# Second pass of a hybrid decoder layer on eight cores: v and conv jobs in blocks of four

## Chip, cores and metric

One Trainium2 chip, 8 cores. Each core computes one of the 8 sequences and runs the same program; the cores exchange nothing. The metric is the device time of the slowest core, in microseconds (us), the median of several runs.

## The reference, cut to what matters

```python
# BATCH = 8, SEQ = 4096, D_MODEL = 1024, one layer; heads 8, chunks of 128 positions
h = rmsnorm(x, g_pre) * (1.0 + scale) + shift          # scale, shift, gate from c @ w_ada
p = h @ w_in                                           # 8 column blocks of 1024
# branch A: value * sigmoid(glu) -> causal depthwise conv, 31 taps -> LayerNorm -> silu -> * silu(z) -> @ w_conv_out
# branch B:
u = gelu(p_u)
v = layernorm(gelu(p_v), ln_g, ln_b)
s = einsum("hts,bcshd->bcthd", tril(w_s), v) + b_s     # mixing inside a chunk, per head
y_b = (u * s * silu(p_z)) @ w_sgu_out
merged = sigmoid(p_gA) * y_a + sigmoid(p_gB) * y_b
x = x + gate * (merged @ w_o); out = rmsnorm(x, g_final)
```

## The kernel before, in words

The program of a core has three passes. The first (to about 306 us) normalizes x, computes the conv branch's value and gate for 8 strips of 512 positions and stores the product to scratch in HBM (scr_a). The third (from about 480 us) computes the rest for 8 strips of 512 positions, with weight pieces of 1 MB streamed from scratch (load_piece, L1120) into four slots. The change is in the second pass.

**The second pass** has 8 groups g, each with 8 steps t. TensorE (PE) has three kinds of jobs here, each with one PSUM bank as output:
- v(g, t), L432: 8 matmuls of 512 columns, half t % 2 of the v projection of chunk 4g + t // 2.
- conv(g, t), L442: 6 matmuls of 256 columns, the convolution of 16 channels as banded matrices (toep) against rows of scr_a (Rb).
- mix(g, h), L334: 4 matmuls of 128 columns, the position mixing of head h for the four chunks of group g. The mixes of a group run one to two groups later, in places that mixes_at (L56) gives: for g > 1 the last two mixes of group g - 2 stand at steps 0 and 1, those of g - 1 at steps 2 to 7. Group 7 has its own places, and the mixes of group 6 end at its step 4.

pe_order (L80) writes the order of all PE jobs out by hand. From it come the bank of each job (its number modulo 8, L121) and what it waits for: the job 8 places earlier must have been read out (take, L291; freed_by, L132).

**ScalarE (ACT)**, L544 to L572, does three things in program order: at step t it reads v out with Gelu into v32 (L551), reads conv out with a bias into yR (L563, two instructions), at odd t waits until those are complete and issues the store of yR to scr_y (L570, a DMA on its own queue); at even t it ends with v_norm (L537) of the chunk before, which writes vn. v_norm waits for pool_nmr of that chunk and for pe_mix at 8 * (c // 4 - 1): vn has two buffers, so the first chunk of group g waits for mix(g - 2, 7).

**VectorE (DVE)**, L803 to L810, for each chunk: waits until both Gelu halves are out, two BATCH_NORM_STATS2, an aggregate and an add (small_stats, L648), and then the read-out of the mixes of the two steps (L796). **GpSimd (POOL)**, L1024 to L1037, for each chunk: rstd (L950), the negated mean (L1033), then one quarter of the next group's toep (L977), which waits until the conv jobs that read the old quarter are done; after a group the cast of one weight block to scratch (L966). Neither program is touched.

**SyncE (SP)** issues in order. load_R(g + 1, 0) (L1106) waits for conv(g, 3) and load_R(g + 1, 1) for conv(g, 7); conv(g, 0) and conv(g, 4) wait for them on PE (ld_R). In group 7 load_piece(0) waits for mix(6, 7) (pe_mix 56); then load_piece(1) waits for the last v job, load_y(0) (L1141) for the last four stores to scr_y to have landed; load_piece(2) and the pieces behind it are queued behind load_y(0). The third pass begins with zb on pieces 0 and 1 and u on pieces 2 and 3.

Of the kernel before, what the change touches and what calls it, by code (L numbers as in the profile page):

```python
# [9 lines left out]
AF = mybir.ActivationFunctionType  # L10
# [5 lines left out]
NB = S // PH  # L16
# [4 lines left out]
NCOL = 64  # L21
# [34 lines left out]
def mixes_at(g, t):  # L56

    o = []
    if g > 1 and t < 2:
        o.append((g - 2, 6 + t))  # L60
    if 0 < g < 7 and t > 1:
        o.append((g - 1, t - 2))
    if g == 7:
        o += [(6, h) for h in ((), (0,), (1, 2), (3, 4), (5, 6, 7), (), (), ())[t]]
    return o
# [14 lines left out]
def pe_order():  # L80

    o = [("row", 0, 0), ("row", 0, 1)] + [("tr", 0, k) for k in range(6)]
    o += [("mod", 0, 0), ("tr", 0, 6), ("tr", 0, 7)]
    for i in range(NT):
        if i == 2:
            o += [("mod", 0, 1), ("mod", 0, 2)]
        if i == 4:
            o += [("mod", 0, 3), ("mod", 0, 4)]
        if i == 0:
            o += [("gate", 0, j) for j in range(8)] + [("val", 0, j) for j in range(8)]  # L90
            o += [("tr", 1, k) for k in range(8)]
            continue
        o += [("gate", i, j) for j in range(4)] + [("val", i, j) for j in range(4)]
        o += [("gate", i, j) for j in range(4, 8)]
        for j in range(4, 8):
            if i < NT - 1:
                o += [("tr", i + 1, 2 * j - 8), ("tr", i + 1, 2 * j - 7)]
            o += [("val", i, j)]
    for g in range(8):
        for t in range(8):  # L100
            o += [("v", g, t), ("conv", g, t)]
            o += [("mix", gm, h) for gm, h in mixes_at(g, t)]
    for i in range(NT):
        o += [("zb", i, j) for j in range(4)]
        if i == 0:
            o += [("mix", 7, t) for t in range(8)]
        else:
            o += [("out", i - 1, n) for n in range(8)]
        o += [("zb", i, j) for j in range(4, 8)]
        n = stat_place(i)  # L110
        o += [("u", i, j) for j in range(8)] + [("za", i, j) for j in range(n)]
        o += [("stat", i, 0), ("stat", i, 1)] + [("za", i, j) for j in range(n, 8)]
        for j in range(8):
            o += [("gb", i, j), ("yb", i, j)]
        for j in range(8):
            o += [("ga", i, j), ("ya", i, j)]
    return o + [("out", NT - 1, n) for n in range(8)]
# [33 lines left out]
def build_nc():  # L151
# [18 lines left out]
    scr_y = nc.dram_tensor("scr_y", [D, PH, NB], BF16).ap()  # L170
# [3 lines left out]
    with ExitStack() as stk:  # L174
        sem = {n: stk.enter_context(nc.semaphore(n)) for n in SEMS}
# [9 lines left out]
        hT = at("hT", 0, [128, 8, 32, 128], BF16)  # L185
# [12 lines left out]
        v32 = [at("v32_%d" % k, (136 + 4 * k) * KB, [128, 1024], F32) for k in range(2)]  # L198
        vw = [wb[2], wb[3]]
# [3 lines left out]
        toep = [at("toep%d" % k, Z + (8 + 6 * k) * KB, [128, 24, 8, 16], BF16) for k in range(2)]  # L203
        taps = [at("taps%d" % k, Z + (20 + 3 * k) * KB, [128, 48, 16], F32) for k in range(2)]
        Rb = [at("R%d" % k, Z + 26 * KB + 4128 * k, [128, 8, NB + 2], BF16) for k in range(2)]
        acc = at("acc", Z + 26 * KB, [128, 1024], F32)
        srow = at("srow", Z + 30 * KB, [1, 1024], F32)
        yR = [at("yR%d" % k, Z + off * KB, [128, 4, NB], BF16) for k, off in enumerate((34.5, 36.5, 44.5, 46.5))]
# [25 lines left out]
        cols = at("cols", F + 8 * KB + 544, [128, NCOL + 128], F32)  # L234
# [14 lines left out]
        def bank(kind, i, n):  # L249
            return banks[BANK[(kind, i, n)]]  # L250
# [37 lines left out]
        def tensor_program(pe):  # L288
            on = Waits(pe)

            def take(kind, i, n):  # L291
                prev = PREV[(kind, i, n)]
                if prev is not None:
                    on.wait_ge(*freed_by(prev))
                return banks[BANK[(kind, i, n)]]
# [33 lines left out]
            def mix(g, h):  # L329
                b = take("mix", g, h)  # L330
                on.wait_ge("dve_wsm", 1)
                on.wait_ge("act_vn", 4 * g + 4)
                for c in range(4):
                    last = pe.matmul(b[:, c * 128:(c + 1) * 128], vn[g % 2][:, c, h * 128:(h + 1) * 128],  # L334
                                     wsTm[:, h, :], start=True, stop=True)
                last.then_inc(sem["pe_mix"], 1)
# [29 lines left out]
            b = take("mod", 0, 0)  # L366
# [6 lines left out]
            for q in range(8):  # L373
                last = pe.matmul(b[:, 2 * q:2 * q + 2], srow[0:1, q * 128:(q + 1) * 128], ones32[0:1, 0:2],
                                 start=True, stop=True)
# [24 lines left out]
            for i in range(1, NT):  # L400
                if i == 2:
                    wsflat = wsTm.ap().rearrange("p h t -> p (h t)")
                    for half in range(2):
                        b = take("mod", 0, 1 + half)
                        on.wait_ge("dve_wsm", 1)
                        pe.matmul(b[:, :], ones_bf[:, :], wsflat[:, half * 512:(half + 1) * 512],
                                  start=True, stop=True).then_inc(sem["pe_mod"], 1)
                if i == 4:
                    for half in range(2):
                        b = take("mod", 0, 3 + half)  # L410
# [13 lines left out]
                    in_proj("val", i, j, gluw[3])  # L424

            for g in range(8):
                for t in range(8):
                    c = 4 * g + t // 2
                    b = take("v", g, t)
                    on.wait_ge("ld_w%d" % (t % 2), 16)  # L430
                    for kc in range(8):
                        last = pe.matmul(b[:, :], hT[:, kc, c, :], vw[t % 2][:, kc, :],  # L432
                                         start=(kc == 0), stop=(kc == 7))
                    last.then_inc(sem["pe_v"], 1)
                    b = take("conv", g, t)
                    k = t // 4
                    on.wait_ge("ld_R%d" % k, 16 * (g + 1))
                    on.wait_ge("pool_toep", 4 * g + t // 2 + 1)
                    for gg in range(2):
                        q = 2 * (t % 4) + gg  # L440
                        for bk in range(3):
                            last = pe.matmul(b[:, gg * NB:(gg + 1) * NB],  # L442
                                             toep[k][:, 3 * q + bk, :, :], Rb[k][:, q, 2 - bk:2 - bk + NB],
                                             start=(bk == 0), stop=(bk == 2))
                    last.then_inc(sem["pe_conv"], 1)
                    for gm, h in mixes_at(g, t):
                        mix(gm, h)

            for i in range(NT):
                w = piece(i, "zb", 0)  # L450
# [14 lines left out]
                for k in range(2):  # L465
                    b = take("stat", i, k)
# [24 lines left out]
        def scalar_program(act):  # L491
            on = Waits(act)
# [44 lines left out]
            def v_norm(c):  # L537
                k = c % 2
                on.wait_ge("pool_nmr", c + 1)
                on.wait_ge("pe_mix", 8 * (c // 4 - 1))  # L540
                act.activation(out=vn[c // 4 % 2][:, c % 4, :], in_=v32[k][:, :], func=AF.Identity,
                               bias=nmr[k], scale=rstd1[k]).then_inc(sem["act_vn"], 1)

            for g in range(8):  # L544
                for t in range(8):
                    u = t // 2
                    if g == 0 and t == 0:
                        on.wait_ge("dve_gate", 2)
                    on.wait_ge("act_vn", 4 * g + u - 1)
                    on.wait_ge("pe_v", 8 * g + t + 1)  # L550
                    act.activation(out=v32[u % 2][:, (t % 2) * 512:(t % 2) * 512 + 512],  # L551
                                   in_=bank("v", g, t)[:, :], func=AF.Gelu).then_inc(sem["act_v"], 1)
                    m = 4 * g + t // 2
                    if m >= 4:
                        on.wait_ge("st_y%d" % (m % 4), 16 * (m // 4))
                    elif m < 2:
                        on.wait_ge("st_wo%d" % m, 64)
                    else:
                        on.wait_ge("dve_wo", 8)
                    on.wait_ge("pe_conv", 8 * g + t + 1)  # L560
                    for gg in range(2):
                        ch = 16 * g + 2 * t + gg
                        act.activation(out=yR[m % 4][:, 2 * (t % 2) + gg, :],  # L563
                                       in_=bank("conv", g, t)[:, gg * NB:(gg + 1) * NB], func=AF.Identity,
                                       bias=cols[:, NCOL + ch:NCOL + ch + 1],
                                       scale=1.0).then_inc(sem["act_conv"], 1)
                    if t % 2 == 1:
                        on.wait_ge("act_conv", 4 * m + 4)
                        dst = scr_y.rearrange("(g c) p n -> (c p) g n", c=8)[:, 4 * m:4 * m + 4, :]
                        act.dma_start(out=dst, in_=yR[m % 4].ap()).then_inc(sem["st_y%d" % (m % 4)], 16)  # L570
                    if t % 2 == 0 and (g > 0 or t > 0):
                        v_norm(4 * g + t // 2 - 1)  # L572
            def high_parts(i):
                on.wait_ge("act_sq", 8 * i + 8)
                for k, src in ((0, S1), (1, S2)):
# [758 lines left out]
```

## Time and profile before

| what | us |
|---|---|
| median of 3 runs | 1415.87 (1415.11 to 1582.53) |
| the profiled execution | 1411.49 |
| its span on the slowest core (core 3) | 1409.9 |
| spans of the eight cores | 1395.7 to 1409.9 |
| PE busy, of 1409.9 | 1346.3 (95%) |
| ACT busy | 570.4 (40%) |
| DVE busy | 775.8 (55%) |
| POOL busy | 352.0 (25%) |

The span is the time from the first to the last instruction on the core; the profiled execution's own time is 1.6 us more. In the profile's rows L432 is line 432 of the kernel, "out<-in" are the program's names of the tiles, PEld is PE's weight load, and ACTq, SPq and the like are an engine's issuing queue. The start of a row is in us from the span's start.

### The profile page before, as it was taken

The page shows a single profiled execution, that of the slowest core. Times are in us where ns is not written, and L with a number is a line of the kernel's source. Part 1 is how long each engine was busy: PE and PEld are TensorE (multiplying, and loading weights), DVE is VectorE, ACT ScalarE, POOL GpSimd, SP SyncE. Part 2 cuts the span into 40 slices and gives each one's busy share as a digit, 9 for nine tenths or more (in the row PEclk, how much of TensorE's full clock was granted, in tenths as well). Part 3 has the DMA queues.
Part 4 walks back from the last instruction along what each step waited for, and adds up shares of the span by engine and source line. Part 5 has one row for each costly group of instructions (what it writes and reads, how often), then busy time and mean ns, then how long its engine had stood idle before and what let it go on. Part 6 is the DMA issues. An engine that isn't in the chain of part 4 may idle for free.

```text
span 1409.9 us, 21071 instructions; the slowest of 8 cores (1395.7 to 1409.9 us)
## 1 busy us (share of the span) xinstructions
PE 1346.3 (95%) x6630; PEld 643.6 (46%) x6630; DVE 775.8 (55%) x1294; ACT 570.4 (40%) x895; POOL 352.0 (25%) x321
## 2 busy tenths in 40 slices
PE   4999999999999978999999999999999999999996
PEld 1445545545655533444444444444444444444442
DVE  5357544424555556277368357448538638726735
ACT  0345434436777535135134324424423523513520
POOL 0413100007666222032032013112203203203202
PEclk9999999999999989999999999999999999999998
DMA  9989988536778873376457358357456447636652
GB/s 295 321 277 191 192 166 187 141 100 153 145 162 166 166 246 119 123 242 219 163 193 255 145 198 266 138 209 249 147 192 238 160 162 237 226 122 236 212 186 83
DMA packets 109404, 268.99 MB, mean 191 GB/s; under 512 B 6000, under 2 KB 73968, under 8 KB 91888
## 3 DMA queue, kind: packets, MB, share of 16 engines
q1 hardware_dynamic: 75760, 242.48, 50.8%
q0 software_dynamic: 16640, 16.78, 10.3%
q10 hardware_dynamic: 16896, 8.39, 2.1%
q8 instruction: 56, 0.92, 0.3%
q14 instruction: 52, 0.43, 0.1%
HBM read 248.75 MB, written 50.33 MB: 212 GB/s over the span
## 4 chain that ended last, share of the span: by engine, by line
PE 74%; DMA 9%; DVE 8%; issue 4%; ACT 2%; POOL 2%; SPq 0%; DVEq 0%; POOLq 0%; ACTq 0%
PE ps L313 41%; PE ps L320 8%; PE ps L345 7%; PE ps L432 6%; PE ps L480 5%; DMA sb_R<-scr_a 3%; DVE sb_t32b L906 3%; DMA scr_a<-sb_aTs 2%; PE ps L442 2%; PE ps L390 2%; PE ps L305 2%; DMA sb_ada<-w_ada 2%; DVE sb_rstdB L899 2%; POOL sb_t32a L1052 2%; DMA sb_wb<-scr_w 1%
## 5 line engine op out<-in xcount | busy, mean ns | idle before, releaser
L313 PE MATMUL ps<-sb_hT,sb_wb 128*128 128x512 bf16 x2560 | 580.5, 381 | 17.7 <-DMA sb_wb<-scr_w 9.1
L313 PEld LDWEIGHTS ps<-sb_hT,sb_wb 128*128 128x128 bf16 x2560 | 250.4, 98 | 325.1 <-issue 28.7
L313 PE MATMUL ps<-sb_hT,sb_glu_all 128*128 128x512 bf16 x896 | 199.8, 381 | 0.3 <-ACT sb_hT L497 0.3
L1045 POOL TENSOR_TENSOR sb_S<-sb_S,sb_sq 128x512 f32<-128x512 f32 x56 | 73.9, 1319 | 469.3 <-ACT sb_sq L591 466.1
L950 POOL TENSOR_TENSOR sb_small<-sb_small 128x1 f32<-128x1 f32 x96 | 67.2, 700 | 350.4 <-DVE sb_small L658 245.6
L313 PEld LDWEIGHTS ps<-sb_hT,sb_glu_all 128*128 128x128 bf16 x896 | 88.0, 98 | 102.0 <-issue 3.2
L1052 POOL TENSOR_TENSOR sb_t32a<-sb_ys,sb_meanB 128x512 f32<-128x512 bf16 x64 | 79.3, 1249 | 197.6 <-DVE sb_rstdB L899 169.9
L928 DVE TENSOR_TENSOR sb_mbt<-ps,sb_sg 128x512 bf16<-128x512 f32 x64 | 44.3, 692 | 142.5 <-PE ps L320 142.5
L432 PE MATMUL ps<-sb_wb,sb_hT 128*128 128x512 bf16 x512 | 121.0, 379 | 0.0
L480 PE MATMUL ps<-sb_s,sb_wb 128*128 128x512 bf16 x512 | 120.9, 379 | 0.0
L320 PE MATMUL ps<-sb_ys,sb_wb 128*128 128x512 bf16 x512 | 120.9, 379 | 0.0
L345 PE MATMUL ps<-sb_wb,sb_ms 128*128 128x512 bf16 x512 | 111.8, 379 | 1.6 <-DVE sb_ms L932 1.6
L631 ACT ACTIVATE sb_sg<-ps 128x512 bf16<-128x512 f32 x64 | 38.2, 597 | 182.8 <-PE ps L313 182.8
L729 DVE TENSOR_TENSOR sb_aTs<-ps,sb_sg 128x512 bf16<-128x512 f32 x60 | 40.5, 689 | 111.7 <-PE ps L313 84.2
L906 DVE TENSOR_TENSOR sb_t32b<-sb_t32a,sb_rstdB 128x512 f32<-128x512 f32 x64 | 88.6, 1395 | 11.7 <-POOL sb_t32a L1052 11.7
L922 DVE TENSOR_TENSOR sb_ms<-ps,sb_sg 128x512 bf16<-128x512 f32 x64 | 42.1, 688 | 91.2 <-PE ps L480 79.4
L977 POOL TENSOR_TENSOR sb_toep<-sb_cst,sb_taps 128x1536 bf16<-128x1536 f32 x32 | 90.7, 2838 | 0.1
L817 DVE TENSOR_TENSOR sb_s<-sb_s,sb_sg 128x512 bf16<-128x512 bf16 x128 | 54.3, 451 | 52.4 <-ACT sb_sg L602 41.4
L345 PEld LDWEIGHTS ps<-sb_wb,sb_ms 128*128 128x128 bf16 x512 | 50.1, 98 | 62.3 <-issue 2.1
L621 ACT ACTIVATE sb_ys<-sb_t32b,sb_cols 128x512 bf16<-128x512 f32 x64 | 51.9, 810 | 64.8 <-DVE sb_t32b L906 64.8
L320 PEld LDWEIGHTS ps<-sb_ys,sb_wb 128*128 128x128 bf16 x512 | 50.1, 98 | 60.4
L480 PEld LDWEIGHTS ps<-sb_s,sb_wb 128*128 128x128 bf16 x512 | 50.0, 98 | 60.5 <-issue 0.3
(102 smaller groups left out, 1413.6 us busy)
## 6 DMA issues: line engine op xcount, KB each, us to landing
sb_wb<-scr_w SPq DMA_DIRECT2D x128, 1024.0 KB, 6.7
sb_xn<-x SPq DMA_DIRECT2D x32, 512.0 KB, 17.6
sb_xf<-x SPq DMA_DIRECT2D x32, 512.0 KB, 9.8
out<-sb_xf SPq DMA_DIRECT2D x32, 512.0 KB, 3.7
scr_w<-w_in POOLq DMA_DIRECT2D x10, 1024.0 KB, 22.1
sb_ada<-w_ada SPq DMA_DIRECT2D x8, 1024.0 KB, 19.9
scr_a<-sb_aTs SPq DMA_DIRECT2D x16, 512.0 KB, 12.5
sb_R<-scr_a SPq DMA_DIRECT2D x16, 512.0 KB, 6.5
```

The lines of the kernel that those rows point to most:

```text
L313: last = pe.matmul(b[:, :], w[:, kc, (n % 4) * 128:(n % 4) * 128 + 128], h_strip(i, kc), start=(kc == 0), stop=(kc == 7))
L320: last = pe.matmul(b[:, :], w[:, kc, (n % 4) * 128:(n % 4) * 128 + 128], rhs[:, kc, :], start=(kc == 0), stop=(kc == 7))
L345: last = pe.matmul(b[:, :], ms[:, kc, u * 128:(u + 1) * 128], w[:, kc, :], start=(kc == 0), stop=(kc == 7))
L432: last = pe.matmul(b[:, :], hT[:, kc, c, :], vw[t % 2][:, kc, :], start=(kc == 0), stop=(kc == 7))
L480: last = pe.matmul(b[:, :], w[:, kc, (j % 4) * 128:(j % 4) * 128 + 128], s_strip(i, kc), start=(kc == 0), stop=(kc == 7))
L621: act.activation(out=ys[:, j, :], in_=t32b[j % 2][:, :], func=AF.Silu, bias=col(C_CLB, j), scale=col(C_CLG, j)).then_inc(sem["act_ysilu"], 1)
L817: dve.tensor_tensor(out=s_strip(i, j), in0=s_strip(i, j), in1=chunks(sg[j % 4][:, :]), op=ALU.mult).then_inc(sem[name], 1)
L906: dve.tensor_tensor(out=t32b[j % 2][:, :], in0=t32a[j % 2][:, :], in1=rstdB[:, :], op=ALU.mult).then_inc(sem["dve_lnmul"], 1)
L950: pool.tensor_tensor(out=rstd1[k][:, :], in0=tmp1[k][:, :], in1=neghalf[:, 0:1], op=ALU.pow).then_inc(sem["pool_rstd"], 1)
L977: pool.tensor_tensor(out=toep[k][:, sl, :, :], in0=E8.unsqueeze(1).unsqueeze(3).to_broadcast([128, 12, 8, 16]), in1=taps[j % 2][:, 12 * q: ...
L1045: pool.tensor_tensor(out=S2[:, :], in0=S2[:, :], in1=sq[j % 2][:, :], op=ALU.add).then_inc(sem["pool_s2"], 1)
L1052: pool.tensor_tensor(out=t32a[j % 2][:, :], in0=ys[:, j, :], in1=meanB[:, :], op=ALU.subtract).then_inc(sem["pool_sub"], 1)
```

## The change

In pe_order, in PE's program and in ACT's program a group becomes two halves. In each half the four v jobs (t = 4 half to 4 half + 3) come first and then the four conv jobs, each followed by the mixes of its step. On ACT the four v read-outs come first, with v_norm of the chunk before right behind the read-out of an even t, and then the four conv read-outs with the two stores. Banks and bank waits follow from the new order. DVE, POOL and SP stay as they were.

```diff
     for g in range(8):
-        for t in range(8):
-            o += [("v", g, t), ("conv", g, t)]
-            o += [("mix", gm, h) for gm, h in mixes_at(g, t)]
+        for half in range(2):
+            o += [("v", g, t) for t in range(4 * half, 4 * half + 4)]
+            for t in range(4 * half, 4 * half + 4):
+                o += [("conv", g, t)] + [("mix", gm, h) for gm, h in mixes_at(g, t)]
...
             for g in range(8):
-                for t in range(8):
-                    c = 4 * g + t // 2
-                    b = take("v", g, t)
...
+                for half in range(2):
+                    for t in range(4 * half, 4 * half + 4):
+                        c = 4 * g + t // 2
+                        b = take("v", g, t)
...
+                        last.then_inc(sem["pe_v"], 1)
+                    for t in range(4 * half, 4 * half + 4):
+                        b = take("conv", g, t)
+                        on.wait_ge("ld_R%d" % half, 16 * (g + 1))
+                        on.wait_ge("pool_toep", 4 * g + t // 2 + 1)
...
+                        last.then_inc(sem["pe_conv"], 1)
+                        for gm, h in mixes_at(g, t):
+                            mix(gm, h)
...
             for g in range(8):
-                for t in range(8):
...
-                    if t % 2 == 0 and (g > 0 or t > 0):
-                        v_norm(4 * g + t // 2 - 1)
+                for half in range(2):
+                    for t in range(4 * half, 4 * half + 4):
+                        v_out(g, t)
+                        if t % 2 == 0 and (g > 0 or t > 0):
+                            v_norm(4 * g + t // 2 - 1)
+                    for t in range(4 * half, 4 * half + 4):
+                        conv_out(g, t)
```

v_out and conv_out are new functions that hold the old lines L546 to L552 and L553 to L570, with the same waits and the same instructions.

## Rows read from the trace of the kernel before

**Rows 1.** Cores: span and mean granted PE clock.
```profile
core 3: 1409.9 us, clock 0.984
...
core 7: 1406.4 us, clock 0.986
```

**Rows 2.** Windows, the whole second pass, core 3: busy time of each engine.
```profile
306.40:481.30 174.90, 166.08 (x1121) 99.83 (x1119) 90.69 (x183) 126.01 (x224) 108.04 (x97) 1.00 0.74 154
```

**Rows 3.** Waits of PE, 290 to 500 us, core 3, then core 7: total, times, longest.
```profile
PE ps L442 <- DMA sb_R<-scr_a: 7.3, 3, 3.2
...
PE ps L442 <- DMA sb_R<-scr_a: 2.7, 1, 2.7
```

**Rows 4.** Timeline of PE, one step of group 3: start, duration, engine, line.
```profile
385.72 1.89 PE L432 MATMUL ps<-sb_wb,sb_hT 128*128 128x512 bf16 x8
...
387.44 0.82 PE L442 MATMUL ps<-sb_R,sb_toep 128*128 128x256 bf16 x6
...
388.10 0.39 PE L334 MATMUL ps<-sb_wsTm,sb_vn 128*128 128x128 bf16 x4
388.32 1.89 PE L432 MATMUL ps<-sb_wb,sb_hT 128*128 128x512 bf16 x8
```

**Rows 5.** Timeline of PE, ACT and POOL at the end of group 0.
```profile
324.61 1.24 ACT L541 ACTIVATE sb_vn<-sb_v,sb_small 128x1024 bf16<-128x1024 f32 x1 [0.39 <-POOL sb_small L1033]
...
325.50 1.89 PE L432 MATMUL ps<-sb_wb,sb_hT 128*128 128x512 bf16 x8
...
325.75 0.58 ACT L551 ACTIVATE sb_v<-ps 128x512 f32<-128x512 f32 x1
326.23 0.83 ACT L563 ACTIVATE sb_yR<-ps,sb_cols 128x256 bf16<-128x256 f32 x2
...
327.13 0.37 ACTq L570 DMA_DIRECT2D scr_y<-sb_yR  x1
...
327.66 0.60 ACT L551 ACTIVATE sb_v<-ps 128x512 f32<-128x512 f32 x1 [0.60 <-PE ps L432]
...
329.22 0.27 POOL L1033 TENSOR_SCALAR sb_small<-sb_small 128x1 f32<-128x1 f32 x1 [0.17 <-POOL sb_small L950]
...
329.58 1.24 ACT L541 ACTIVATE sb_vn<-sb_v,sb_small 128x1024 bf16<-128x1024 f32 x1 [0.59 <-POOL sb_small L1033]
```

**Rows 6.** Timeline of ACT, group 4: conv read-out and v_norm back to back.
```profile
396.19 0.84 ACT L563 ACTIVATE sb_yR<-ps,sb_cols 128x256 bf16<-128x256 f32 x2 [2.68 <-PE ps L442]
396.92 1.24 ACT L541 ACTIVATE sb_vn<-sb_v,sb_small 128x1024 bf16<-128x1024 f32 x1
```

**Rows 7.** Line L1113, the 16 loads of R: time from issue to landing.
```profile
DMA to landing us min/median/max: 4.1/6.5/15.2
```

**Rows 8.** The chain that ended last, from the last store to the third pass.
```profile
481.16 6.91 DMA scr_y<-sb_yR
488.67 15.90 DMA sb_wb<-scr_w
504.95 21.32 PE ps L313 x88
```

**Rows 9.** Timeline at the end of the second pass, core 3.
```profile
473.09 6.84 SPq L1139 DMA_DIRECT2D sb_wb<-scr_w  x2
...
481.16 0.37 ACTq L570 DMA_DIRECT2D scr_y<-sb_yR  x1
...
481.33 1.02 PE L313 MATMUL ps<-sb_hT,sb_wb 128*128 128x512 bf16 x4 [1.23 <-DMA sb_wb<-scr_w]
...
504.95 15.28 PE L313 MATMUL ps<-sb_hT,sb_wb 128*128 128x512 bf16 x60 [7.86 <-DMA sb_wb<-scr_w]
```

**Rows 10.** Windows, core 3, the last from core 7; third number from the end: PE clock.
```profile
350.00:352.00 2.00, 1.04 (x11) 0.93 (x12) 0.00 (x0) 0.13 (x1) 2.00 (x1) 1.00 0.62 185
...
506.00:510.00 4.00, 4.00 (x12) 1.44 (x11) 2.20 (x4) 1.38 (x2) 0.00 (x0) 0.58 0.97 386
...
350.00:370.00 20.00, 20.00 (x131) 11.78 (x129) 9.06 (x19) 14.64 (x26) 11.95 (x11) 0.92 0.74 140
```

More of the change, by code:

```diff
@@ L426, in tensor_program @@
             for g in range(8):
-                for t in range(8):
-                    c = 4 * g + t // 2
-                    b = take("v", g, t)
[L430 to L447, printed above, removed]
+                for half in range(2):
+                    for t in range(4 * half, 4 * half + 4):
+                        c = 4 * g + t // 2
+                        b = take("v", g, t)
+                        on.wait_ge("ld_w%d" % (t % 2), 16)
+                        for kc in range(8):
+                            last = pe.matmul(b[:, :], hT[:, kc, c, :], vw[t % 2][:, kc, :],
+                                             start=(kc == 0), stop=(kc == 7))
+                        last.then_inc(sem["pe_v"], 1)
[3 more added lines that the diff above has]
+                        on.wait_ge("pool_toep", 4 * g + t // 2 + 1)
+                        for gg in range(2):
+                            q = 2 * (t % 4) + gg
+                            for bk in range(3):
+                                last = pe.matmul(b[:, gg * NB:(gg + 1) * NB],
+                                                 toep[half][:, 3 * q + bk, :, :], Rb[half][:, q, 2 - bk:2 - bk + NB],
+                                                 start=(bk == 0), stop=(bk == 2))
+                        last.then_inc(sem["pe_conv"], 1)
+                        for gm, h in mixes_at(g, t):
+                            mix(gm, h)
@@ L542, in v_norm @@
                                bias=nmr[k], scale=rstd1[k]).then_inc(sem["act_vn"], 1)
-            for g in range(8):
-                for t in range(8):
[L546 to L570, printed above, removed]
-                    if t % 2 == 0 and (g > 0 or t > 0):
-                        v_norm(4 * g + t // 2 - 1)
@@ new lines, in v_out, with conv_out @@
+            def v_out(g, t):
+                u = t // 2
+                if g == 0 and t == 0:
+                    on.wait_ge("dve_gate", 2)
+                on.wait_ge("act_vn", 4 * g + u - 1)
+                on.wait_ge("pe_v", 8 * g + t + 1)
+                act.activation(out=v32[u % 2][:, (t % 2) * 512:(t % 2) * 512 + 512],
+                               in_=bank("v", g, t)[:, :], func=AF.Gelu).then_inc(sem["act_v"], 1)
+            def conv_out(g, t):
+                m = 4 * g + t // 2
+                if m >= 4:
+                    on.wait_ge("st_y%d" % (m % 4), 16 * (m // 4))
+                elif m < 2:
+                    on.wait_ge("st_wo%d" % m, 64)
+                else:
+                    on.wait_ge("dve_wo", 8)
+                on.wait_ge("pe_conv", 8 * g + t + 1)
+                for gg in range(2):
+                    ch = 16 * g + 2 * t + gg
+                    act.activation(out=yR[m % 4][:, 2 * (t % 2) + gg, :],
+                                   in_=bank("conv", g, t)[:, gg * NB:(gg + 1) * NB], func=AF.Identity,
+                                   bias=cols[:, NCOL + ch:NCOL + ch + 1],
+                                   scale=1.0).then_inc(sem["act_conv"], 1)
+                if t % 2 == 1:
+                    on.wait_ge("act_conv", 4 * m + 4)
+                    dst = scr_y.rearrange("(g c) p n -> (c p) g n", c=8)[:, 4 * m:4 * m + 4, :]
+                    act.dma_start(out=dst, in_=yR[m % 4].ap()).then_inc(sem["st_y%d" % (m % 4)], 16)
```

## The prediction

> **What bounds the kernel now.** I read the cores first: they differ by more than any step below, and core 3 sets the time with 1409.9 us, core 7 is next with 1406.4 [rows 1]. Then the windows of the second pass: PE is busy 166.08 of 174.90 us at full clock, ACT 126.01 [rows 2]. Then PE's waits in that stretch: on core 3 it stands three times, 7.3 us in all, before a conv job for a load of R; on core 7 once, 2.7 us [rows 3]. The reader should see that the pass is PE's, but for this wait, and that the slowest core is the one with the longest wait. Last I read the timelines of ACT and its neighbours, since the change reorders ACT too. A step of PE is 1.72 us of v, 0.66 of conv and 0.22 of mix, from start to start [rows 4]. Today ACT has a conv read-out to do while the statistics of a chunk are worked out, and so that latency rarely holds up PE.
>
> **The change part by part.**
>
> *The wait for R goes.* A load of R for the next group's first half is issued after conv(g, 3), in the middle of a group, before and after. Today it is wanted after half a group and one v job: 10.4 + 1.7 = 12.1 us. Landing takes 4.1 to 15.2 us [rows 7]; the longest leaves 15.2 - 12.1 = 3.1, which is the 3.2 in [rows 3]. With four v jobs ahead it is wanted after 10.4 + 4 x 1.72 = 17.3 us, more than the longest. I take the wait as gone: 7.3 us on core 3, 2.7 on core 7. Toep gets the same extra time, and the stores to yR's four buffers come as far apart as before; both cost nothing.
>
> *PE's own work.* The same jobs with the same matmuls: 4 x 1.72 + 4 x (0.66 + 0.22) = 10.4 us for half a group. No term.
>
> *ACT's order makes a loop.* Follow half a group on ACT from the start of its second v read-out, the one that completes a chunk. Every duration is a start-to-start distance in the rows.
> - From that start to v_norm of the chunk, through DVE's statistics and POOL's two small operations: 325.75 to 329.58 = 3.83 us; POOL's last one starts at 329.22 and lasts 0.27, so ACT does wait for it [rows 5]. The third v read-out lies inside.
> - v_norm to the next v read-out: 324.61 to 325.75 = 1.14. That v read-out to a conv read-out: 325.75 to 326.23 = 0.48 [rows 5].
> - Four conv read-outs. Without a store one takes 396.19 to 396.92 = 0.73 [rows 6]. With a store: ACT waits until both instructions are complete (0.90 after the start), issues for 0.37, and the next instruction starts at 327.66, 1.43 after 326.23 [rows 5]. PE's output had been complete at 325.50 + 1.89 = 327.39, so the issue and not PE held it. Two of each: 4.32.
> - The next half's first v read-out 0.48, then v_norm of the chunk before 1.14, then the second v read-out, and the loop is closed.
>
> Sum: 3.83 + 1.14 + 0.48 + 4.32 + 0.48 + 1.14 = 11.4 us a half, against PE's 10.4. ACT is busy for much of it, but cannot work ahead: nothing stands between the third v read-out and v_norm.
>
> *Why PE cannot run ahead of it.* Half a group is 12 jobs and there are 8 banks: v(g, 4) takes the bank of conv(g, 0), and the next v(g + 1, 0) that of conv(g, 4). So PE starts the next half about 0.9 us after the half's first conv read-out starts, and goes at the loop's pace. In group 0, without mixes, PE needs only 9.5 us a half, yet the read-outs already go at 11.4.
>
> *A second new wait.* v_norm of a group's first chunk waits for mix(g - 2, 7), which now stands behind four v and two conv jobs, at 4 x 1.72 + 2 x 0.66 + 0.22 + 0.39 = 8.8 us into the group. On ACT's clock that is the moment at which the 3.83 us are over too (0.90 + 8.8 = 9.7 against 4.32 + 0.48 + 1.14 + 3.83 = 9.8 after the first conv read-out of the half before). It costs nothing as long as the loop is that slow, and becomes a bound if it is not (first rival). Queued behind the waiting v_norm are the fourth v read-out and all four conv read-outs, and so PE's banks.
>
> *The end of the pass.* PE's first v starts at 306.4; ACT's second v read-out starts at about 310.2 (1.89 + 1.89 us of jobs). Fifteen loops: 310.2 + 15 x 11.4 = 481.2. From there to the last store's issue: 3.83 + 1.14 + 0.48 + 0.73 + 1.43 + 0.73 + 0.90 = 9.2, so 490.4 where it is 481.16 now [rows 9]: 9.3 us later on core 3, with its waits already gone. Core 7 gives up only 2.7 of waits: 9.3 + 7.3 - 2.7 = 13.9 us later.
>
> *Into the third pass.* The chain goes from the last store (6.91 us to land) over load_y(0) to piece 2 (15.90 us) and to u at 504.95 [rows 8]. All of this hangs on the last store, and moves with it. Piece 0 comes closer to the end: its load starts at mix(6, 7), 473.09 now, with 8.2 us to the first zb matmul at 481.33 [rows 9], and behind mix(6, 7) only three conv jobs are left (2 us) where three v and three conv jobs (7.1 us) stood. PE then waits some 6 us for piece 0. But it waits 7.86 us before u today [rows 9], and u still hangs on the store: the new wait takes from the old one. Its cost is bounded by nothing below and, if pieces 0 and 1 asked for together slow each other by a whole piece, by 8.2 - 7.9 + 6 = some 6 us above. I take nothing. A gain comes with it: today u starts at half clock after the long wait, 0.58 in the window 506 to 510 [rows 10], and the 88 matmuls from 504.95 take 21.32 us where 88 x 1.72 / 8 = 18.9 would do [rows 8]. The low clock should now fall on zb, which has slack before u: 2.3 us gained.
>
> *Sum.* Core 7: 1406.4 + 13.9 - 2.3 = 1418.0; core 3: 1409.9 + 9.3 - 2.3 = 1416.9. The slowest core becomes core 7, 8.1 us above the 1409.9 of now. The profiled execution took 1411.49, so 1419.6 of its own time. The median of the runs is 1415.87, 4.4 above the profiled execution; I put the same 8.1 on it: **1424.0 us**, 0.6% slower. If those 4.4 are more waiting for R, they go too, and 1419.6 is the median; this is inside the range.
>
> Of the issue of a DMA the rows say 0.37 us, and 0.53 until ACT goes on, beside landing times of microseconds. The Trainium skill, DMA: Bandwidth & Descriptors, section "Issuing engines are not separate DMA queues", calls the sequencer's time to start a DMA usually small relative to the DMA. Taken at nothing it would shorten the loop to 10.4 us and lead to the first rival; the rows decide against it here.
>
> **The rivals.**
>
> *First, the loop is short enough, and only the mixing wait is new.* If ACT overlaps more than I count (the issue of a store beside the next read-out, two times 0.53 a half), the loop is 10.4 us like PE's. Then v_norm of a first chunk is bound by the mix: 8.8 us, then 1.14 + 0.48 + 0.9 = 11.4 us until v(g, 4) may start, where PE would be there after 10.4: 1.0 us for each of groups 2 to 7, 6 us. Core 3: -7.3 + 6 - 2.3 = -3.6, 1406.3; core 7: -2.7 + 6 - 2.3 = +1.0, 1407.4. The slowest is 2.5 below 1409.9, so 1413.4: not slower. For it: ACT's busy share of 72% of the pass [rows 2]. Against it: the 0.53 stand in [rows 5]. It decides where the loop falls below 10.4 + 0.5.
> The Trainium skill, Perfetto Trace Analysis, section "Identifying the Most-Contended Engine", says to take the engine with the highest occupancy as the bottleneck. By that rule PE stays the bound and the order of ACT is free; its time would be that of this rival or below.
>
> *Second, PE's clock.* PE would stand about 1 us in each half. On core 3 the clock stayed at 1.00 after a wait of 3.2 us, but on core 7 the 20 us behind its one wait have 0.92, 1.6 us lost [rows 10]. If every half lost 1.6 us, PE would need 12.0 a half against 11.4: 0.6 x 14 = 8.4 us more, 1432.4. Against it: the mean clock over the pass, with three waits, is 1.00 [rows 2].
>
> *Third, the DMA queue at the end of the pass.* Pieces 0 and 1 together delay each other and the last store; up to the 6 us above, 1430.0. For it: DMA engines are busy 0.97 of the time around 506 us [rows 10]. Against it: both pieces are asked for earlier before the last store than piece 1 is now.
>
> **How the numbers follow.** Forecast 0.66, first rival 0.17, second 0.06, third 0.11. The range reaches from a little below the first rival's 1413.4 to a little above the second's 1432.4, some us either way for the spread of runs: 1411 to 1434. All four cases lie within 2% (28 us), which is about what a measurement of this kernel can tell from no change; faster by over 2% would need more than all waits of the pass, and I give it 0.01; slower by over 2% needs the second and third together and more, 0.03.
>
> **What would show it.** Right: no wait of L442 for R on any core; the last store's issue near 490 on core 3; ACT idle before L541 for POOL's L1033 once in each half, some 2 to 3 us each; PE idle before L432 or L442 for ACT's L563 or L551, about 1 us a half, 15 us in all; conv read-outs with a store 1.43 apart from the next; a wait of some 6 us before zb's first matmul and a shorter one before u. Wrong: the last store near 476 to 480 (first rival); a PE clock below 1.00 in the pass (second); u starting more than 24 us after the last store (third); or read-outs of v waiting for PE in mid-pass, as now.

## The result and the profile after

The changed kernel takes 1430.14 us (median of four runs, 1429.56 to 1430.67); against the kernel before the ratio is 1.0103, 95% interval 1.0079 to 1.0128: slower by 1.0%, some 14.6 us. The forecast was 8.1 us more. Every ratio in this document leaves out disturbed executions (one die at a lower clock, or over 1.5% above the kernel's fastest); of the kernel before two were left here, 1415.11 and 1415.87. In a second set, on another chip, the ratio was 1.0066 (1.0038 to 1.0094).

The cores of the profiled execution of the changed kernel (1430.21 us; its slowest core is core 6), where [rows 1] stood before:

```profile
core 3: 1428.3 us, clock 0.985
core 4: 1428.3 us, clock 0.983
core 5: 1421.6 us, clock 0.986
core 6: 1428.6 us, clock 0.985
core 7: 1423.0 us, clock 0.988
```

To see where the time went, cut each core's span at four events that the views of single lines give: the first v matmul, the issue of the last store to scr_y, the first matmul of the LayerNorm sums (L468 before, L470 after; it stands behind u and three za jobs), and the end. Mean of the eight cores, and the slowest core, in us:

| stretch | before, mean | after, mean | before, core 3 | after, core 6 |
|---|---|---|---|---|
| start to first v | 303.5 | 306.5 | 306.4 | 311.0 |
| first v to last store | 169.6 | 186.5 | 174.8 | 188.2 |
| last store to LayerNorm sums | 45.0 | 45.4 | 44.9 | 45.9 |
| from there to the end | 883.6 | 883.8 | 883.8 | 883.5 |

The second pass is 16.9 us longer on the mean. It was 167.0 to 174.8 us before, by how long a core waited for R, and is 184.8 to 188.2 now with no such wait on any core. The first pass is 4.6 us later on the slowest core; it holds no edit, and a later experiment shows how much it varies without one.

ACT of core 6 over one half and the start of the next (timeline). It answers to [rows 5] and [rows 6]:

```profile
374.95 1.07 ACT L552 ACTIVATE sb_v<-ps 128x512 f32<-128x512 f32 x2
378.80 1.24 ACT L543 ACTIVATE sb_vn<-sb_v,sb_small 128x1024 bf16<-128x1024 f32 x1 [2.77 <-POOL sb_small L1044]
379.94 0.58 ACT L552 ACTIVATE sb_v<-ps 128x512 f32<-128x512 f32 x1
380.42 1.56 ACT L566 ACTIVATE sb_yR<-ps,sb_cols 128x256 bf16<-128x256 f32 x4
382.06 0.37 ACTq L573 DMA_DIRECT2D scr_y<-sb_yR  x1
382.58 1.57 ACT L566 ACTIVATE sb_yR<-ps,sb_cols 128x256 bf16<-128x256 f32 x4 [0.60 <-ACT sb_yR L566]
384.23 0.37 ACTq L573 DMA_DIRECT2D scr_y<-sb_yR  x1
384.75 0.60 ACT L552 ACTIVATE sb_v<-ps 128x512 f32<-128x512 f32 x1 [0.60 <-ACT sb_yR L566]
385.24 1.23 ACT L543 ACTIVATE sb_vn<-sb_v,sb_small 128x1024 bf16<-128x1024 f32 x1
386.38 1.07 ACT L552 ACTIVATE sb_v<-ps 128x512 f32<-128x512 f32 x2
390.32 1.24 ACT L543 ACTIVATE sb_vn<-sb_v,sb_small 128x1024 bf16<-128x1024 f32 x1 [2.87 <-PE ps L335]
```

Read it as a loop: from 374.95 to 386.38 are 11.43 us. ACT stands 2.77 us for POOL's last statistic, 0.60 twice behind a store, and in this half not at all for PE's v. In the half that begins a group it waits for the mix instead (L335), and v_norm comes 3.94 instead of 3.85 us after the second v read-out.

PE of the same half, timeline:

```profile
379.51 0.82 PE L444 MATMUL ps<-sb_R,sb_toep 128*128 128x256 bf16 x6
380.66 0.38 PE L335 MATMUL ps<-sb_wsTm,sb_vn 128*128 128x128 bf16 x4 [0.33 <-ACT sb_v L552]
381.39 7.07 PE L434 MATMUL ps<-sb_wb,sb_hT 128*128 128x512 bf16 x32 [0.35 <-ACT sb_yR L566]
```

PE's last mix waits for the bank of the fourth v job, and the next v job for that of the first conv job. The next such v start is 392.91, 11.5 us on.

Waits in the stretch 290 to 520 us, core 6, against PE's waits in [rows 3]; first the awaiting engine, then the releaser, total, times and longest:

```profile
ACT sb_vn L543 <- POOL sb_small L1044: 26.7, 10, 2.9
...
ACT sb_vn L543 <- PE ps L335: 17.2, 6, 2.9
...
ACT sb_yR L566 <- ACT sb_yR L566: 9.0, 15, 0.6
...
PE ps L335 <- ACT sb_v L552: 7.7, 12, 2.8
ACT sb_v L552 <- PE ps L434: 7.4, 10, 1.1
...
PE ps L434 <- ACT sb_yR L566: 3.8, 11, 0.3
...
PE ps L434 <- ACT sb_v L552: 2.4, 1, 2.4
```

PE's waits for R have become waits for ACT, 7.7 + 3.8 + 2.4 = 13.9 us, where some 15 were forecast; ACT's own are 26.7 for the statistics, 17.2 for the mix and 9.0 behind the stores, and only 7.4 for PE's v.

The end of the pass, timeline and then the chain, against [rows 8] and [rows 9]:

```profile
494.58 0.84 SPq L1150 DMA_DIRECT2D sb_wb<-scr_w  x2
...
499.21 0.37 ACTq L573 DMA_DIRECT2D scr_y<-sb_yR  x1
...
499.35 0.87 POOL L977 DMA_DIRECT2D scr_w<-w_conv_out  x1 [0.28 <-issue]
...
500.95 8.45 PE L314 MATMUL ps<-sb_hT,sb_wb 128*128 128x512 bf16 x32 [4.53 <-DMA sb_wb<-scr_w]
...
524.62 20.64 PE L314 MATMUL ps<-sb_hT,sb_wb 128*128 128x512 bf16 x88 [6.53 <-DMA sb_wb<-scr_w]
```

```profile
499.21 13.13 DMA scr_y<-sb_yR
512.94 11.44 DMA sb_wb<-scr_w
```

Both weight pieces are now asked for 4.6 us before the last store. POOL issues its last cast, 1 MB written to scratch, 0.1 us after that store, where it was 2.6 us in the kernel before (core 3, timeline):

```profile
483.79 0.87 POOL L966 DMA_DIRECT2D scr_w<-w_conv_out  x1 [0.28 <-issue]
```

The store takes 13.13 us to land where it took 6.91. Which of the two, the pieces or the cast, delays it is a question for the experiments. PE waits 4.53 us before zb and 6.53 before u, and both then start at low clock: zb's 32 matmuls take 8.45 us, where a full-clock block of 32 in the pass takes 7.07; the 88 of u and three za jobs take 20.64.

### The profile page after: what moved, and what is told of

Its sections match the earlier page's. It is cut to its first block, busy times and chain, and to the rows that moved or that the text cites. A ratio compares the mean times of both kernels' runs of the same rounds, so it can differ in the third digit from the quotient of the medians.

```text
span 1428.6 us, 21071 instructions; the slowest of 8 cores (1413.9 to 1428.6 us)
## 1 busy us (share of the span) xinstructions
PE 1352.9 (95%) x6630; PEld 645.2 (45%) x6630; DVE 780.8 (55%) x1294; ACT 564.2 (39%) x895; POOL 354.9 (25%) x321
## 4 chain that ended last, share of the span: by engine, by line
PE 64%; DVE 12%; DMA 7%; issue 6%; ACT 5%; SPq 3%; POOL 2%; DVEq 0%; ACTq 0%; POOLq 0%
PE ps L314 37%; PE ps L321 8%; PE ps L346 6%; PE ps L434 6%; PE ps L482 5%; DMA scr_a<-sb_aTs 2%; DVE sb_t32b L917 2%; DMA sb_gate_f<-w_in 2%; DVE sb_rstdB L910 1%; DVE sb_small L660 1%; DMA sb_gateb<-b_gate_row 1%; POOL sb_t32a L1063 1%; PE ps L306 1%; DVE sb_small L661 1%; ACT sb_yR L566 1%
## 5 line engine op out<-in xcount | busy, mean ns | idle before, releaser
L1056 POOL TENSOR_TENSOR sb_S<-sb_S,sb_sq 128x512 f32<-128x512 f32 x56 | 79.1, 1412 | 475.8 <-ACT sb_sq L602 472.4
L1063 POOL TENSOR_TENSOR sb_t32a<-sb_ys,sb_meanB 128x512 f32<-128x512 bf16 x64 | 79.4, 1250 | 193.7 <-DVE sb_rstdB L910 166.1
L434 PE MATMUL ps<-sb_wb,sb_hT 128*128 128x512 bf16 x512 | 114.9, 383 | 6.3 <-ACT sb_yR L566 3.8
L434 PEld LDWEIGHTS ps<-sb_wb,sb_hT 128*128 128x128 bf16 x512 | 49.6, 98 | 66.3 <-issue 10.5
## 6 DMA issues: line engine op xcount, KB each, us to landing
scr_a<-sb_aTs SPq DMA_DIRECT2D x16, 512.0 KB, 12.1
```

What stands on the lines that cost most here:

```text
L1056: pool.tensor_tensor(out=S2[:, :], in0=S2[:, :], in1=sq[j % 2][:, :], op=ALU.add).then_inc(sem["pool_s2"], 1)
L1063: pool.tensor_tensor(out=t32a[j % 2][:, :], in0=ys[:, j, :], in1=meanB[:, :], op=ALU.subtract).then_inc(sem["pool_sub"], 1)
```

## The experiments

Each is the changed kernel with one edit, where nothing else is said; "pass" is the distance from the first v matmul to the issue of the last store. They ran on three other chips; each ratio is to the kernel before on the same chip.

**v_norm behind the second conv read-out.**

```diff
-                        if t % 2 == 0 and (g > 0 or t > 0):
+                        if t % 4 == 0 and (g > 0 or t > 0):
                             v_norm(4 * g + t // 2 - 1)
                     for t in range(4 * half, 4 * half + 4):
                         conv_out(g, t)
+                        if t % 4 == 1:
+                            v_norm(4 * g + t // 2)
```

> Edit of the changed kernel: ACT does v_norm of the half's first chunk after its second conv read-out instead of before the fourth v read-out; all else as changed. Theory (a loop of 11.4 us through ACT, DVE and POOL sets the pace of the second pass): the 3.83 us of statistics now lie beside v and conv read-outs, ACT's work of half a group is 8.5 us against PE's 10.4, PE sets the pace: from the first v job to the last store's issue 167 to 169 us on every core (188 with the change), no wait for R, time about 1410 (20 below the changed kernel, ratio to before 0.995). Rival (blocks of four cost PE by themselves, through banks and mixing): that distance stays above 180 us and the time above 1422.

The pass is 167.9 to 168.2 us on all eight cores, with no wait for R: PE's own pace. ACT of its slowest core (timeline):

```profile
385.60 0.60 ACT L552 ACTIVATE sb_v<-ps 128x512 f32<-128x512 f32 x1 [1.13 <-PE ps L434]
386.26 1.72 ACT L566 ACTIVATE sb_yR<-ps,sb_cols 128x256 bf16<-128x256 f32 x4
388.06 0.37 ACTq L573 DMA_DIRECT2D scr_y<-sb_yR  x1
388.58 1.24 ACT L543 ACTIVATE sb_vn<-sb_v,sb_small 128x1024 bf16<-128x1024 f32 x1 [0.60 <-PE ps L335]
```

ACT waits for PE's v again, and the statistics pass beside the conv read-outs. The ratio to before is 0.9974 (0.994 to 1.0008): 18.4 us of the pass gone by one moved instruction. The same jobs in the same blocks cost PE nothing by themselves, so the rival falls. It is not clearly faster than the kernel before, although all waits for R are gone: on the mean of the cores the pass is only 1.5 us shorter than before (169.6 on the first chip), and the stretch from the last store to the LayerNorm sums is 46.8 us where it was 45.0.

**The two old mixes ahead of the conv jobs.** They stand behind v(g, 0) and v(g, 1), on PE and in its order:

```diff
-            o += [("v", g, t) for t in range(4 * half, 4 * half + 4)]
             for t in range(4 * half, 4 * half + 4):
-                o += [("conv", g, t)] + [("mix", gm, h) for gm, h in mixes_at(g, t)]
+                o += [("v", g, t)] + [("mix", gm, h) for gm, h in mixes_at(g, t) if gm == g - 2]
+            for t in range(4 * half, 4 * half + 4):
+                o += [("conv", g, t)] + [("mix", gm, h) for gm, h in mixes_at(g, t) if gm != g - 2]
```

> Edit of the changed kernel: the two mixes of group g - 2 stand behind v(g, 0) and v(g, 1) instead of behind conv(g, 0) and conv(g, 1), so v_norm of a group's first chunk no longer waits for a conv job. Theory of the loop: the wait for mixing ended at about the moment at which the statistics were ready, so little changes: 186 to 188 us from first v to last store, time 1428 to 1430. Rival (the wait for mixing is what slows the pass, 1.0 us in each of six groups): 182 us, time 1424.

185.0 to 187.2 us, mean 185.7 where the changed kernel has 186.5. Its time, 1435.15 and 1439.13 us in two executions, has no interval and decides nothing; the pass does, and the 182 us of the rival did not come. The wait for the mix was one that stands beside another: taken away, the statistics end the same wait.

**The stores of a half issued in the next half**, after its third v read-out, where ACT waits anyway (the last two in place):

```diff
+                        if t % 4 == 2 and (g > 0 or t > 4):
+                            y_store(4 * g + t // 2 - 3)
+                            y_store(4 * g + t // 2 - 2)
```

> Edit of the changed kernel: the two stores of a half are issued in the next half, after its third v read-out, where ACT waits for the statistics anyway (the last two where they were). Theory of the loop: 1.4 us leave it (two times 1.43 - 0.73), it falls to 10.0 below PE's 10.4, and the wait for the mixing takes over in groups 2 to 7 (6 us): 175 to 177 us from first v to last store, time about 1418. Rival (the issue of a store costs ACT nothing, the loop is something else): no change, 188 us and 1430.

Six cores have 175.6 to 178.2, as expected; cores 6 and 7 have 183.0 and 185.5. There ACT waits for a store to land before it may write yR again, a wait that the edit made, since the store starts half a group later, and PE waits once for R, 1.7 and 1.8 us (core 7, timeline):

```profile
399.79 0.47 ACT L566 ACTIVATE sb_yR<-ps,sb_cols 128x256 bf16<-128x256 f32 x1 [3.40 <-DMA scr_y<-sb_yR]
```

Time: ratio 1.0017 (0.9974 to 1.006). On the six cores the pass fell by about 10 us, so the issue of the stores was a term of the loop. Its whole share can't be read off, as the mix became the bound.

**Piece 1 asked for only after the last conv read-out** (one wait more on SP, act_conv at 128, ahead of load_piece(1)).

> Edit of the changed kernel: SP asks for weight piece 1 only once ACT has read out the last conv job (it was asked for together with piece 0, before the last store). Theory (the last store landed in 13 us instead of 7 because two pieces were ahead of it in the DMA engines): the last store lands in 7 to 9 us, u starts 21 to 23 us after its issue (25.4 on core 6 of the changed kernel), time 2 to 3 us lower, 1427.5. Rival (the DMA engines are full either way): the store lands sooner but load_y and piece 2 later by as much, no change.

The last store lands in 8.5 us on the mean (3.1 to 11.4) instead of 10.9, but u starts 26.4 us after its issue where the changed kernel has 24.5: not sooner, but 1.9 later. My theory of this piece falls. The rival has the direction; that piece 1 is now in the way of load_y and piece 2 is how I explain it, and no run takes it apart. Ratio 1.0071 (1.0023 to 1.0119).

**The kernel before and the changed kernel, both profiled on one chip.**

> The kernel before, unchanged, profiled on the chip of this set: what the first pass, the second pass and the stretch behind it take on each core here. If the first pass differs by chip and run and not by kernel, its first v job starts some 8 us later than on the first chip (310 to 316 us, as in the four experiments before), with 167 to 175 us from first v to last store and 23 to 25 from there to u. Rival (the change lengthens the first pass too): first v at 300 to 306.

> The changed kernel, unchanged, profiled on the chip of this set: 185 to 188 us from first v to last store on every core, whenever the pass begins; first v job as late as in the kernel before here. Ratio to before 1.01.

The first v matmul is at 305.9 to 318.1 us before (mean 312.9) and at 303.0 to 318.7 after (mean 310.7): the first pass varies by core, run and chip. Between the kernels it differs by 2.9 us one way on the first chip and by 2.2 the other way here, so no effect of the change on it is seen. The pass is 167.0 to 175.0 before (R waits of 0 to 6.2) and 184.8 to 187.9 after. The kernel before has a ratio of 1.0011 (0.9963 to 1.0059) to itself, its runs lie between 1417 and 1449; the changed kernel 1.0066, as said.

**Blocks of two** on PE and ACT.

```diff
-        for half in range(2):
-            o += [("v", g, t) for t in range(4 * half, 4 * half + 4)]
+        for half in range(4):
+            o += [("v", g, t) for t in range(2 * half, 2 * half + 2)]
```

> One size changed: blocks of two (two v jobs, two conv jobs with their mixing) on PE and ACT. Theory of the loop: a block of two has one statistics latency of 3.83 us, of which two conv read-outs (0.73 + 1.43) and a v read-out (0.48) cover 2.6, and then v_norm 1.14: 5.0 us for a block against PE's 5.2, so PE sets the pace. R is wanted 10.4 + 3.4 = 13.8 us after its load is asked for, so a wait of at most 1.4 stays where landing takes 15.2. From first v to last store 167 to 170 us; time between the kernel with v_norm moved and 3 us above it. Rival (blocks as such cost PE, each block a bank wait): more than 180 us.

Four cores have 166.1 to 170.1, so PE sets the pace there and not the loop. The other four have 177.9 to 186.1, with 9.9 to 15.4 us of waits for R; without these waits they too are at 168.0 to 170.7, so the rival falls on all eight (core 1, waits of PE):

```profile
PE ps L444 <- DMA sb_R<-scr_a: 15.4, 3, 7.4
```

The loads of R landed after up to 22.0 us there and not 15.2. This profile is of an execution that lies high among the kernel's (1437.0; the lowest 1415.5), so these long waits are not put down to the blocks of two; the ratio is 0.9961 (0.9916 to 1.0007). The loop's rule for the size held. My bound for R did not: 15.2 us was the longest of one core in one execution, and the profile of the next experiment has a load of 20.1.

**v_norm moved, and the last cast in the third pass.** In group 7 POOL issues no cast; it comes after the first strip's LayerNorm.

```diff
-                cast()
+                if g < 7:
+                    cast()
...
+                if i == 0:
+                    cast()
```

> The changed kernel with v_norm behind the second conv read-out (as in the first experiment), and with POOL's last cast of a weight block issued after the first strip's LayerNorm in the third pass instead of at the end of the second. Theory (the stretch from last store to u is set by the bytes that the DMA engines move in it): the cast's 1 MB written and 2 MB read leave the stretch, last store to u falls from 25.8 us on the mean of the cores to 20 to 23, time 3 to 5 us below the kernel with v_norm moved alone. Rival (the stretch is a chain of latencies, store, load_y, piece 2): less than 1 us lower.

From last store to LayerNorm sums 38.6 us on the mean instead of 46.8, with u right behind zb and at full clock (core 3, timeline; the mixes stand at 497.78, between the two zb blocks):

```profile
488.45 9.49 PE L314 MATMUL ps<-sb_hT,sb_wb 128*128 128x512 bf16 x32 [5.50 <-DMA sb_wb<-scr_w]
...
499.56 26.06 PE L314 MATMUL ps<-sb_hT,sb_wb 128*128 128x512 bf16 x120
```

Median 1411.23 us, ratio 0.9869 (0.9822 to 0.9916): faster than both kernels, and by more than I expected. What the cast costs in its new place is small: from the LayerNorm sums to the end it is 884.7 us on the mean, with v_norm moved alone 883.7.

**The cast alone**, in the changed kernel and in the kernel before.

> The changed kernel with POOL's last cast issued in the third pass and nothing else. Theory (two separate costs, the loop in the pass and the bytes behind it): the pass stays at 185 to 188 us from first v to last store, the stretch from last store to u falls from 24.8 to 20 to 22 on the mean of the cores, and u starts at full clock (88 matmuls in 19 us instead of 21); time 5 to 7 us below the changed kernel. Rival (the cast only helps where v_norm is moved): less than 2 us.

> The kernel before with POOL's last cast issued in the third pass and nothing else. Theory: the wait for R stays (0 to 7 us, 167 to 175 us from first v to last store), last store to u falls from 23.8 to 18 to 20, u at full clock: ratio to before 0.995 to 0.997. Rival (that saving needs the blocks of four): no change.

In the changed kernel the pass stays at 185.2 to 188.6 and the stretch behind it falls to 37.8 us; ratio 0.999 (0.9952 to 1.0029), with 1.0066 to 1.0103 without the edit. In the kernel before it is 36.6 us, with 45.0 and 44.8 in the two profiles without the edit; ratio 0.9883 (0.9817 to 0.9949). So the two costs are separate. The ratios fell by more than the some 8 us of the stretch, 0.6%, explain (I had expected 0.995 to 0.997 in the kernel before); no other stretch of the traces became shorter with the cast, and the intervals are wide. With the cast gone from there the last store of the changed kernel lands in 5.2 to 7.6 us on all eight cores, though both pieces are asked for as early as before: it is the cast that the slow landing of 13.13 us needs, and not the pieces alone. The chain of the kernel before with the late cast, core 3:

```profile
491.97 7.20 DMA scr_y<-sb_yR
499.77 9.77 DMA sb_wb<-scr_w
509.78 19.15 PE ps L313 x88
```

Piece 2 takes 9.77 us instead of 15.90, and u's 88 matmuls 19.15 instead of 21.32 [rows 8].

**Both, and the mixes of group 6 in the first half of group 7**: `((), (0, 1), (2, 3, 4), (5, 6, 7), (), (), (), ())` in mixes_at.

> Blocks of four with v_norm moved, the last cast late, and the mixes of group 6 all in the first half of group 7 (steps 1 to 3), so that weight piece 0 is asked for 8 us sooner. Theory (with the cast gone PE's wait of 3 to 6 us before zb, and the low clock behind it, are what is left before u): zb starts without a wait and at full clock, u starts 2 to 5 us sooner, time 2 to 4 us below the kernel with both edits. Rival (u then waits for piece 2 behind load_y): the wait moves from zb to u, less than 1 us.

The stretch is 35.0 us on the mean, 3.5 less than without, but 32.0 to 40.3 by core; one core still waits 7.4 us for a piece. Its two lowest runs are 1407.61 and 1410.07; there is no interval, so whether it beats 1411.23 stays open.

## Why the prediction was right or wrong

The sign was right, and so was the loop that sets the pace of the pass. The size was too small: 8.1 us against 14.6 (11 to 18 by the interval). Two steps failed, the gain on the way into the third pass and the first pass taken as fixed on each core, and one term was sized too small, the pass. On the slowest core, in us:

| stretch | the sum, core 7 | measured, core 6 |
|---|---|---|
| start to first v | 304.9 | 311.0 |
| first v to last store | 185.4 | 188.2 |
| last store to LayerNorm sums | 44.0 | 45.9 |
| from there to the end | 883.7 | 883.5 |
| span | 1418.0 | 1428.6 |

The means of the eight cores tell the size of the miss without the first pass: forecast 184.0 - 169.6 - 2.3 = 12.1 us more, measured 16.9 + 0.4 = 17.3, with 2.5 of the miss in the pass and 2.7 in the stretch. By its steps:

- **The wait for R goes**: yes, in both profiles. The slack behind it was thinner than I put it: with v_norm moved and the cast late, one core waited 2.7 us for R in spite of the blocks of four, as a load took 20.1 us to land where I had 17.3 to spare.
- **The loop of 11.4 us**: 11.43 on core 6 in a half that opens no group. Moving v_norm out of it brought the pass to PE's pace, and moving the stores took some 10 us on six cores; two terms of the sum are tested by this.
- **The mixing wait costs nothing**: right to 0.1 to 0.2 us a group, as the edit of the mixes shows (186.5 and 186.8 us against 185.7, over six groups).
- **First v to last store 184.0 us** (490.4 - 306.4): 186.5 on the mean, 188.2 on core 6. (For core 7 the sum adds 13.9 to its 171.5, a pass of 185.4, though the same loop would give 184.0 there too.) Fifteen loops take 172.0 to 172.1 us where nothing disturbs them, for 171.0 in the sum.

  Two things were left out. At the start DVE may not begin the statistics before the first pass's last stores to scr_a have landed. Alternating jobs hid that; now it is on the loop, and on core 6 the first v_norm comes some 5.1 us after the second v read-out, 1.3 more than in the loop (DVE's row in the timeline below). And in one half PE ran at low clock. On core 6, after waits of 2.45 and 2.78 us for ACT, 32 v matmuls took 8.75 us instead of 7.07 (windows of core 6, PE clock third from the end). This is the second rival, once in the pass and not in each half. In the two profiles of the changed kernel the first thing lengthens the loop on seven of sixteen cores, the second on seven, and the three with neither have 184.8 to 185.2. DVE's row, and then the windows:

```profile
316.80 0.70 DVE L660 BATCH_NORM_STATS2 sb_small<-sb_v 128x6 f32<-128x512 f32 x1 [4.82 <-DMA scr_a<-sb_aTs]
```

```profile
357.00:361.00 4.00, 4.00 (x12) 1.49 (x11) 2.07 (x5) 2.69 (x7) 2.77 (x3) 0.57 0.34 100
361.00:366.00 5.00, 5.00 (x27) 2.55 (x26) 1.65 (x4) 2.15 (x3) 2.42 (x4) 1.00 0.71 149
```

- **Into the third pass, a gain of 2.3 us**: this step failed. I let the new wait before zb take from the old one before u, and counted the clock as won. The new wait came, 3.4 to 6.2 us on the first chip, and the old one shrank, from 7.0 to 9.0 us to 3.1 to 6.5; but it did not go, and u started at low clock again: from there to the LayerNorm sums 21.0 us on the mean where it was 21.1. Of the 2.3 us hardly anything was won, and u starts 0.6 us later after the last store (24.5 instead of 23.8), which lands later, load_y and piece 2 with it. The stretch became 0.4 us longer on the first chip and 1.2 on the second (44.8 to 46.0).

  What stands in the way there is the cast: without its bytes u follows zb at full clock in the changed kernel, starts some 6 us sooner, and the sums come 8 us sooner. That asking for both pieces early delays the stretch is not borne out: with piece 1 asked for later u did not start sooner, and with the cast gone and both pieces early the store landed in 5.2 to 7.6 us.

  That the measured 1430.14 is all but the 1430.0 of the third rival is chance. Nor could its sign, u more than 24 us after the last store, tell it from today: four cores of the kernel before had 24.1 to 24.5.
- **The slowest core**: I took each core's first pass as fixed, and this failed too. It varies by some 15 us between cores and runs, and the core with the longest sum sets the time. On these two profiles that was 4.6 us of the 18.7 between the spans; no run shows it to be of the change.

The first rival needed the issue of stores to be free on ACT; the 0.60 in the rows after speak against it. By the Trainium skill, Perfetto Trace Analysis, section "Identifying the Most-Contended Engine", the most contended engine is the one with the highest occupancy, though TensorE's headroom is to be judged by other figures than its busy share. That would have been PE, with 95% of the pass before. It is still the busiest in the changed kernel, with 91% on core 6, and the pace is set by ACT's order, with ACT busy 64% (window of the pass; PE is the first busy time, ACT the fourth):

```profile
311.00:499.20 188.20, 171.12 (x1121) 99.77 (x1119) 93.05 (x185) 119.85 (x224) 109.37 (x99) 0.99 0.65 142
```

The Trainium skill, DMA: Bandwidth & Descriptors, section "Issuing engines are not separate DMA queues", has the issue of a DMA small beside its transfer; that is so here too (0.37 us against the 13.13 of the last store), and two issues a half, 0.60 us each until ACT goes on, still make up more than the 1.0 us by which the loop exceeds PE.

## What to carry to other kernels

When jobs are put in larger blocks, follow each in-order engine around one block and add up what can't be overlapped: a latency that another kind of job used to cover comes to the surface, however low the engine's busy share. Then look for one instruction to move, here v_norm, before giving up the blocks. And read off what else moves bytes in the stretch that ends on a load: the late cast took 8 us from the stretch, and the waits for R that the change was about were 2.2 us on the mean of the cores and 7.3 at most.

## What the runs showed of the hardware

In the changed kernel the last store of 256 KB landed in 5.6 to 9.2 us on the core of each pair (0 and 1, 2 and 3, and so on) that issued it first, counted from each core's own start, and in 11.8 to 16.7 us on the one that issued it later, in all eight pairs of the two profiles. In the kernel before it was 6.4 to 7.7 us on every core. In the changed kernel with the last cast moved out of the stretch it was 5.2 to 7.6 us on every core, first or later. So the slow landing on the later core needs a cast in the stretch. Whether it is the cast of the other core of the pair that slows the store is a guess; no run here tells it apart.

PE's waits alone did not tell when the clock fell. In the profile of the changed kernel cores 0, 1, 2, 3 and 7 stood 1.3 us and then 2.8 us (1.27 to 1.32, 2.77 to 2.79), one half apart; behind the second wait 0, 3 and 7 ran some matmuls at low clock, and 1 and 2 did not.
